# Recurrent layers of a hybrid backbone: another place for the projections, and an output product in two parts

**Profiler page.** One profiled execution on the slowest core, in us unless ns is written; L12 is line 12 of the kernel. 1 busy time (PEld: TensorE's weight loads), 2 busy tenths in 40 slices (PEclk: granted clock), 3 DMA queues, 4 the chain that ended last, 5 costly groups with the idle time before them and its releaser, 6 DMA issues.

```text
span 3641.6 us, 47104 instructions; the slowest of 8 cores (3626.4 to 3641.6 us)
## 1 busy us (share of the span) xinstructions
PE 3135.2 (86%) x16048; PEld 1422.7 (39%) x16352; DVE 1932.6 (53%) x2623; ACT 1648.5 (45%) x2133; POOL 191.3 (5%) x248
## 2 busy tenths in 40 slices
PE   1577699999997889999899998999996675899997
PEld 0232244444454434444333333444442221344443
DVE  1588654434664744444666665444444887544445
ACT  3688651122543531114777775411135878512215
POOL 1000000000000000000011000000000000000000
PEclk8788799999997899999999998999998887999999
DMA  9252425453344234543345431445342103412212
GB/s 191 32 70 35 116 47 73 67 82 45 49 83 88 36 59 69 82 67 52 61 89 86 86 74 30 67 73 82 59 99 52 24 12 62 101 24 47 38 33 93
DMA packets 239945, 239.70 MB, mean 66 GB/s; under 512 B 42848, under 2 KB 195552, under 8 KB 239712
## 3 DMA queue, kind: packets, MB, share of 16 engines
q0 software_dynamic: 171840, 163.07, 30.4%
q1 hardware_dynamic: 67872, 73.59, 7.5%
HBM read 352.88 MB, written 33.69 MB: 106 GB/s over the span
## 4 chain that ended last, share of the span: by engine, by line
PE 73%; ACT 10%; issue 7%; DVE 6%; DMA 2%; SPq 0%; DVEq 0%; ACTq 0%; POOL 0%; POOLq 0%
PE ps L839 24%; PE ps L819 22%; PE ps L520 3%; PE ps L740 3%; PE ps L567 3%; PE ps L762 3%; PE ps L497 3%; PE ps L586 2%; PE ps L525 2%; PE ps L668 2%; DVE scr L1253 1%; ACT scr L1152 1%; PE ps L799 1%; DMA wr<-w_mod 1%; PE ps L696 1%
## 5 line engine op out<-in xcount | busy, mean ns | idle before, releaser
L819 PE MATMUL ps<-h,wr 128*128 128x512 bf16 x4005 | 891.8, 379 | 45.9 <-ACT scr L1170 40.7
L839 PE MATMUL ps<-scr,wr 128*128 128x512 bf16 x4004 | 900.8, 379 | 4.9
L1170 ACT ACTIVATE scr<-ps 128x512 f32<-128x512 f32 x512 | 304.1, 595 | 1199.1 <-PE ps L819 1193.0
L1563 DVE TENSOR_TENSOR scr<-scr 128x512 bf16<-128x512 f32 x512 | 354.1, 692 | 564.6 <-ACT scr L1170 564.6
L1573 DVE SCALAR_TENSOR_TENSOR xT<-ps,mod,xT 128x512 f32<-128x512 f32 x512 | 384.3, 751 | 457.4 <-PE ps L839 455.7
L819 PEld LDWEIGHTS ps<-h,wr 128*128 128x128 bf16 x4096 | 396.5, 98 | 529.5 <-issue 60.3
L839 PEld LDWEIGHTS ps<-scr,wr 128*128 128x128 bf16 x4096 | 399.3, 98 | 479.1
L904 ACT ACTIVATE scr<-xT 128x512 bf16<-128x512 f32 x288 | 178.4, 623 | 254.8 <-DVE xT L1573 87.9
L520 PE MATMUL ps<-scr,wr 128*128 128x512 bf16 x250 | 118.8, 475 | 182.9 <-ACT xT L978 78.0
L1152 ACT ACTIVATE scr<-ps 128x1024 bf16<-128x1024 f32 (+3 forms) x256 | 218.2, 853 | 119.5 <-DVE ps L1531 67.6
L1531 DVE TENSOR_TENSOR ps<-ps,scr 128x128 f32<-128x128 f32 (+1 forms) x448 | 197.6, 493 | 131.6 <-PE ps L740 130.3
(11 more groups left out here) (124 smaller groups left out, 2804.6 us busy)
## 6 DMA issues: line engine op xcount, KB each, us to landing
wr<-w_ff POOLq DMA_DIRECT2D x64, 1024.0 KB, 8.8
wr<-w_mod POOLq DMA_DIRECT2D x40, 1024.0 KB, 11.8
xT<-xin SPq DMA_DIRECT2D x56, 256.0 KB, 9.7
scr<-w_mod POOLq DMA_DIRECT2D x8, 1024.0 KB, 15.5
scr<-fbias POOLq DMA_DIRECT2D x16, 512.0 KB, 6.0
k_out<-wr SPq DMA_DIRECT2D x32, 256.0 KB, 3.0
v_out<-wr SPq DMA_DIRECT2D x32, 256.0 KB, 3.4
xd<-xT SPq DMA_DIRECT2D x32, 256.0 KB, 3.1
```

What stands on the lines that cost most here:

```text
L819: mm = pe.matmul(ps[:, (v - 1) % 3, :], w1[:, k, (c % 4) * 128:(c % 4 + 1) * 128], h[:, k, tb * TB:(tb + 1) * TB], start=(k == 0), stop=(k ...
L839: mm = pe.matmul(ps[:, 3 + (v - 1) % 3, :], w2[:, k % 4, oc * 128:(oc + 1) * 128], hid[:, k, tb * TB:(tb + 1) * TB], start=(k == 0), stop= ...
L1170: act.activation(out=rl[(v - 1) % 2], in_=ps[:, (v - 1) % 3, :], func=AF.Relu).then_inc(s_relu, 1)
L1563: dve.tensor_tensor(out=hid[:, c, tb * TB:(tb + 1) * TB], in0=r, in1=r, op=ALU.mult).then_inc(s_hid, 1)
```

**Starting point.**

| what | value |
|---|---|
| time, median of 3 | 3641.39 us (3641.37 to 3642.81) |
| time of the profiled execution | 3643.15 us |
| its span, slowest core | 3641.6 us (cores 3626.4 to 3641.6 us) |
| busy PE / DVE / ACT | 86% / 53% / 45% of the span |
| granted clock, mean of the slowest core | 0.939 |
| 182 to 273 us (layer 0): PE, DVE, ACT busy | 64.31, 79.15, 76.16 us of 91; granted clock 0.83 |
| 2910 to 3000 us (layer 3): PE, DVE, ACT busy | 61.70, 75.12, 70.01 us of 90; granted clock 0.81 |

**Computes.**

```python
# DEPTH = 4 layers; mixer kinds by i % 3: 0 = RG-LRU, 1 = convolution module, 2 = attention
def _linear_scan(a, bx, h0):
    bx = bx.at[:, 0].add(a[:, 0] * h0)
    ...
    return h

def _lru_direction(xf, w_a, b_a, w_x, b_x, lam, h0):
    r = jax.nn.sigmoid(_block_diag(xf, w_a, b_a))
    ig = jax.nn.sigmoid(_block_diag(xf, w_x, b_x))
    log_a = -LRU_C * r * jax.nn.softplus(-lam.astype(F32))
    a = jnp.exp(log_a)
    bx = jnp.sqrt(-jnp.expm1(2.0 * log_a)) * (ig * xf)
    return _linear_scan(a, bx, h0.astype(F32))

def _lru_mixer(h, w_in, conv_w, conv_b, w_a, b_a, w_x, b_x, lam, w_out, h0):
    gate_br, rec = jnp.split(h @ w_in, 2, axis=-1)
    xf = _dwconv_centred(rec, conv_w, conv_b).astype(F32)
    hs_f = _lru_direction(xf, w_a[0], b_a[0], w_x[0], b_x[0], lam[0], h0[:, 0])
    hs_b = jnp.flip(_lru_direction(jnp.flip(xf, 1), w_a[1], b_a[1], w_x[1], b_x[1], lam[1], h0[:, 1]), 1)
    final = jnp.stack([hs_f[:, -1], hs_b[:, 0]], axis=1)
    y = (hs_f + hs_b).astype(h.dtype) * jax.nn.gelu(gate_br, approximate=True)
    return y @ w_out, final

def _trunk(x, cond, is_ctx, lru_h0, ctx_k, ctx_v, P):
    for i in range(DEPTH):
        sh1, sc1, g1, sh2, sc2, g2 = _adaln(cond, P['w_mod'][i], P['b_mod'][i])
        h = _modulate(x, sh1, sc1)
        ...
        x = x + g1 * y
        h = _modulate(x, sh2, sc2)
        x = x + g2 * _sq_relu_mlp(h, P['w_ff1'][i], P['w_ff2'][i])
```

**Patch.** Four things are moved. The projection of chunk 2 stands ahead of the first gate product. Of the later ones, blocks 0 to 2 of chunk k+3 come after the gate-branch products of chunk k, and block 3 of chunk k+2 after its gate product e = 5. In layer 0 the extra modulation products stand after the gate-branch products, and VectorE's part of them ahead of the first scan. The first six tiles of the output product go to banks 0 to 5 and are summed over blocks 0 to 6 ahead of the last scans, and over block 7 after it; the other tiles keep three banks. The three last statistics products of the norm before the layer stand together after the first projection. The residual of token block 1 is loaded early too, into the other half of `hx`.

```diff
--- before.py
+++ after.py
@@ -409,6 +409,9 @@
         def stat_bank(v):
             return {14: 5, 15: 6}.get(v, 6 + v % 2)
 
+        def out_bank(q):
+            return q if q < 6 else 3 + q % 3
+
         def applied(r, q):
 
             if r != 3:
@@ -539,36 +542,51 @@
                                            start=(kc == 0), stop=(kc == NCH - 1))
                     mm.then_inc(s_modmm, 1)
 
+            def out_part(j, q, k0, k1):
+
+                tb, oc = q // NCH, q % NCH
+                wo = wtile(('lout', j, oc // 4))[:, 0:4096].rearrange("p (k n) -> p k n", k=8)
+                w.wait_ge(*tile_ready(TILE_AT['lout', j, oc // 4]))
+                if q == 4 and k0 == 0:
+                    w.wait_ge(s_iev, 80 * j + 79)
+                for k in range(k0, k1):
+                    w.wait_ge(s_ly, 8 * j + k + 1)
+                    mm = pe.matmul(ps[:, out_bank(q), :], wo[:, k, (oc % 4) * 128:(oc % 4 + 1) * 128],
+                                   yb[:, k, tb * TB:(tb + 1) * TB], start=(k == 0), stop=(k == NCH - 1))
+                return mm
+
             def lru(l):
                 j = l // 3
                 for tb in range(NTB):
                     rec(l, 0, tb)
-                    if tb < 3:
-                        stat(2 * l, 29 + tb)
+                    if tb == 0:
+                        for q in range(32 - LAG, 32):
+                            stat(2 * l, q)
                     rec(l, 1, tb)
+                for tb in range(NTB):
+                    rec(l, 2, tb)
                 for k in range(NCH):
                     for e in range(8):
                         gate(l, k, e)
-                        if e < 4 and k + 2 < NCH:
-                            rec(l, k + 2, e)
+                        if e == 5 and 0 < k and k + 2 < NCH:
+                            rec(l, k + 2, 3)
+                    gate(l, k, 8)
+                    gate(l, k, 9)
                     if l == 0 and k < 4:
                         mod_extra(k)
-                    gate(l, k, 8)
-                    gate(l, k, 9)
+                    if k + 3 < NCH:
+                        for tb in range(3):
+                            rec(l, k + 3, tb)
+                for q in range(6):
+                    out_part(j, q, 0, 7)
                 w.wait_ge(s_ly, 8 * j + 8)
-                for tb in range(NTB):
-                    for oc in range(NCH):
-                        q = tb * NCH + oc
-                        wo = wtile(('lout', j, oc // 4))[:, 0:4096].rearrange("p (k n) -> p k n", k=8)
-                        w.wait_ge(*tile_ready(TILE_AT['lout', j, oc // 4]))
-                        if q >= 3:
-                            w.wait_ge(s_lres, 32 * j + q - 2)
-                        for k in range(NCH):
-                            mm = pe.matmul(ps[:, 3 + q % 3, :], wo[:, k, (oc % 4) * 128:(oc % 4 + 1) * 128],
-                                           yb[:, k, tb * TB:(tb + 1) * TB], start=(k == 0), stop=(k == NCH - 1))
-                        mm.then_inc(s_lo, 1)
-                        if q >= LAG:
-                            stat(2 * l + 1, q - LAG)
+                for q in range(32):
+                    if q >= 6:
+                        w.wait_ge(s_lres, 32 * j + q - 2)
+                        out_part(j, q, 0, 7)
+                    out_part(j, q, 7, 8).then_inc(s_lo, 1)
+                    if q >= LAG:
+                        stat(2 * l + 1, q - LAG)
 
             def pw1(i):
 
@@ -1322,9 +1340,9 @@
                     if k + 2 < NCH:
                         conv(l, k + 2)
                     input_gate(l, k, 1)
-                    recurrence(l, k, 0)
                     if l == 0 and k < 4:
                         mod_extra(k)
+                    recurrence(l, k, 0)
                     recurrence(l, k, 1)
                     states(l, k, 0)
                     states(l, k, 1)
@@ -1342,8 +1360,8 @@
                     for oc in range(NCH):
                         q = tb * NCH + oc
                         w.wait_ge(s_lo, 32 * j + q + 1)
-                        old = hx[:, oc, 512:1024] if tb == 0 else xs(oc, tb)
-                        dve.scalar_tensor_tensor(out=xs(oc, tb), in0=ps[:, 3 + q % 3, :],
+                        old = hx[:, oc, 512 - 512 * tb:1024 - 512 * tb] if tb < 2 else xs(oc, tb)
+                        dve.scalar_tensor_tensor(out=xs(oc, tb), in0=ps[:, out_bank(q), :],
                                                  scalar=mod[:, l, 16 + oc:17 + oc], in1=old, op0=ALU.mult,
                                                  op1=ALU.add).then_inc(s_lres, 1)
                         norm(2 * l + 1, q)
@@ -1727,10 +1745,12 @@
 
             def x_back(j, src):
                 w.wait_ge(s_imm, 80 * j + 80)
-                for c in range(NCH):
-                    sp.dma_start(out=hx[:, c, 512:1024], in_=src[:, c, 0:TB]).then_inc(s_xbk[0], 16)
+                for tb in range(2):
+                    for c in range(NCH):
+                        sp.dma_start(out=hx[:, c, 512 - 512 * tb:1024 - 512 * tb],
+                                     in_=src[:, c, tb * TB:(tb + 1) * TB]).then_inc(s_xbk[tb], 16)
                 w.wait_ge(s_ly, 8 * j + 8)
-                for tb in range(1, NTB):
+                for tb in range(2, NTB):
                     for c in range(NCH):
                         sp.dma_start(out=xs(c, tb), in_=src[:, c, tb * TB:(tb + 1) * TB]).then_inc(s_xbk[tb], 16)
```

**Predicted.** The prediction took ScalarE and VectorE to bound the recurrent layers' chunk loops, with TensorE limiting little. Its gains, 24 (layer 3 loop) + 18 (layer 0 loop) + 8 (norm) + 16 (output product) = 66 us, gave 3575 us, range 3555 to 3598 us.

**After the run.** The kernel now needs 2.3% less time.

The changed kernel took 3561.96 us in the median, against 3642.1 us before: a ratio of 0.9772, 95% interval 0.9752 to 0.9791, so about 83 us or 2.3% less. All three groups of rows shown of before have an answer in the trace of the changed kernel.

What follows compares the result with a forecast made beforehand.

Steps and rivals of the forecast that it cites:

- The bound: Recurrent layers 0 and 3: TensorE sets the pace of little; each channel chunk is a loop of ScalarE and VectorE.
- The gain of a chunk: Layer 3's chunk loop: 4 us gained in each of the six chunks with projections, 24 us in all.
- Layer 0: Layer 0's chunk loop: 2.5 us gained for each of four chunks and 4 us for two, 18 us in all.
- the way to a slower kernel that the prediction named: Projections outlast the GELU wait and delay each next chunk by 3 us net, 12 chunks, about 3660 us; slower 0.03.
- The norm ahead of the layer: Three statistics products moved ahead of three projections: 4 us gained in each layer, 8 us in all.
- The output product: Six tiles on seven of eight blocks run in the wait for the last scan: 8 us a layer, 16 us.
- the chunk terms: Gains counted for the chunk loops: 24 us in layer 3 and 18 us in layer 0.

**Why the prediction was right in direction and its sum too small.**

**The main cause.** The gain comes for nearly three quarters from the chunk loop: with the rearranged loop alone the kernel took 3584.41 us, 60 of the 83 us. In each chunk ScalarE evicts eight gate products of TensorE by tanh, in two turns of four, and later the gate-branch products by GELU. In layer 3 ScalarE's waits for gate products fell from 40.8 to 13.4 us between the first and the last GELU, and the stretch from 245.7 to 217.0 us, at unchanged busy time of ScalarE (204 and 203 us). TensorE's timeline in the kernel before shows what the projections cost there (layer 3, core 0):

```profile
2846.09 0.38 PE L520 MATMUL ps<-scr,wr 128*128 128x512 bf16 x1
...
2846.95 1.89 PE L497 MATMUL ps<-h,wr 128*128 128x512 bf16 x8
2848.68 0.38 PE L520 MATMUL ps<-scr,wr 128*128 128x512 bf16 x1
```

From one gate product to the next it is 2.59 us, 0.86 for the gate product and 1.73 for the projection. ScalarE evicts a gate product in 1.11 us, so it waits 2.59 - 1.11 = 1.48 us each time, which is the wait that its rows show. Behind the gate-branch products the projections fill TensorE's own wait for ScalarE, and the wait is gone. When two of the four projections were put back between the gate products of the changed kernel, with TensorE's work the same, ScalarE waited 2.50 and 1.48 us right behind them, and about 31 us of the gain went.

**The clock's part.** TensorE's clock is a smaller part of the gain. In layer 3 before, TensorE idled 6.9 us for the GELU and then ran its first gate products at the lower of its two levels (granted clock 0.50, which is 1.2 GHz); the projection behind them took 3.02 instead of 1.89 us, and ScalarE's first wait was 2.44 instead of 1.48 us. So 1 us or more of the 5.4 us in a chunk is the clock. In layer 0 the first gate products of four chunks ran at the upper level even before the change, and these chunks lasted 35.8 us where those of layer 3 lasted 37.5; taken as the clock's share, that is 1.7 us. Both figures are estimates from these rows. The waits of 1.48 us behind the projections, and most of the gain, were there in layer 0 all the same (see below).

**The bound.** The prediction said that the loop is ScalarE's and VectorE's and that TensorE has room. That held: between the first and the last GELU of layer 3 VectorE is busy for 196 us in both kernels too. TensorE's busy time fell from 165.8 to 155.7 us, mostly because its products ran at a higher granted clock (0.89 instead of 0.81); 13 of its 608 product records are missing in the second figure.

**The gain of a chunk: the step that missed.** It was put at 4 us, the 5.4 us of waits less an allowance of 1.4 us, on the grounds that gate products without projections between them still made ScalarE wait 0.59 and 1.1 us. A chunk of layer 3 gained 28.7 / 5 = 5.7 us instead. The allowance was read from the wrong place: those two waits lie behind a pause of TensorE and show products at the lower level of the clock (0.43 us from one to the next, granted clock 0.50). The first four gate products now come right behind three projections. On core 4 they run at the upper level, 2.4 GHz (0.22 us from one to the next, granted clock 1.00), and ScalarE waits 0.26 us in all; on core 0, at 0.26 us from one to the next, it waits 0.45 us. With chunk 0, which gained 6.2 us, layer 3's loop gave 35 us where 24 were counted.

**Layer 0: two readings missed, one against the other.** The prediction counted 2.5 us for each of four chunks: the same 4 us, less 1.5 because VectorE now waits for the modulation products ahead of its first scan. Those chunks went from 35.8 us to 31.4 to 32.1 us, 3.8 us each. The wait exists (in one chunk 1.33 us for the first addition and 0.64 us for the second) but cost nothing that shows: the chunks of layer 3, which have no modulation products, now last 31.4 to 32.1 us too. VectorE has a wait for ScalarE's square root at this place anyway (3.29 us in the kernel with the additions put back behind the scan). But there was also less to gain than the 5.4 us of layer 3. In the kernel before, the modulation products stood ahead of the gate-branch products and pushed these back, so that TensorE did not idle for the GELU. Its gate products followed at the upper clock, and ScalarE's first wait was shorter (layer 0, core 4):

```profile
213.55 1.12 ACT L978 ACTIVATE xT<-ps,hb 128x1024 f32<-128x1024 f32 x1 [0.48 <-PE ps L520]
216.14 1.11 ACT L978 ACTIVATE xT<-ps,hb 128x1024 f32<-128x1024 f32 x1 [1.47 <-PE ps L520]
218.73 1.11 ACT L978 ACTIVATE xT<-ps,hb 128x1024 f32<-128x1024 f32 x1 [1.48 <-PE ps L520]
```

These are 3.4 us, and 3.75 us in the chunk before it. With chunk 0 and the chunks behind, layer 0's loop gave 28 us, where 18 were counted.

The place of VectorE's additions of the modulation products carries the whole gain of that loop. With them put back behind the first scan TensorE waited 6.5 and 6.9 us for free banks in the two chunks read, the loop grew from 217.1 to 249.9 us (239.0 before the change), and the kernel took 3589.24 us. So the way to a slower kernel that the prediction named, projections that delay the next chunk, is real, and this one move on VectorE shuts it. Its size was added up wrongly: 3 us lost in each of 12 chunks, less the 24 us of norm and output product, is 12 us more than before, or 3654 us, and not 3660.

**The norm ahead of the layer.** 4 us a layer were counted for the last three statistics products. The difference between the rearranged loop alone and the whole change is 5.8 us in layer 3 and 3.4 us in layer 0, 9 us for 8. In layer 3 ScalarE's wait of 5.36 us for the last of them is gone.

**The output product.** 8 us a layer were counted and 7.2 us came, alone and together with the rest. The prediction took 9 us of products out of the critical stretch, which is what the rows show in the gap (9.2 to 9.3 us), and gave back 1 us for VectorE's residuals. It is TensorE's clock that took it back, and a little more. Behind 10.6 to 11.5 us of idling the six closing products ran at half clock, and so did part of the seventh tile, which took 2.84 instead of 1.89 us. On core 4 that tile began 4.4 us behind the first product after the last scan, instead of 12.4 us: 8.0 us less, of which 0.9 went in the tile itself.

**The sum.** The stages of core 4 give 34.9 + 28.0 + 9.2 + 14.5 = 86.6 us against 66 us predicted; with 3.4 us lost between the two layers this is the measured 83 us. The missing 20.6 us are the chunk terms, 10.9 in layer 3 and 10.0 in layer 0, and 1.2 in the norm, less 1.5 in the output product. The time of 3562 us lies in the stated range, 13 us under the stated 3575 us.

**What to carry to other kernels.**

Where two engines hand small tiles back and forth over two buffers, look for a third, longer piece of work in between: its length, less the slack between the two engines (here 1.73 - (1.11 - 0.86) = 1.48 us), is paid on every tile, and it belongs where its own engine waits for the other. Read the wait that remains after such a move at the clock that the new neighbours will leave, not at that of the rows before. Then follow what releases the moved work: here a two-instruction addition on VectorE, in the old order, would have turned the gain of one layer's loop into a loss.

**What the runs showed of the hardware.**

Cores 0 and 1 ran layer 3 at another pace than the other six. Between 2780 and 2940 us TensorE was busy 134.91 us on core 0 and 113.47 us on core 2, at granted clocks of 0.77 and 0.92:

```profile
2780.00:2940.00 160.00, 134.91 (x476) 51.02 (x474) 148.31 (x88) 149.72 (x110) 9.14 (x12) 0.77 0.23 27
```

```profile
2780.00:2940.00 160.00, 113.47 (x447) 44.37 (x456) 152.39 (x91) 151.28 (x112) 10.01 (x13) 0.92 0.21 29
```

Products started 0.26 us apart there in stretches where the other cores had 0.22, at a granted clock of 0.81 where they are dense (2818 to 2824 us on core 0). It cost little, as TensorE has room: 218.5 and 219.0 us for the loop instead of 217.0. The Trainium skill, page "TensorE: Matmul & The Clock Gate", Part 1, describes a peak-current limit of 13/16 of the clock, 1.95 GHz, for a whole die once three of its cores run dense matmuls. The 0.81 of core 0 is that ratio. But only two of the die's four cores show it here, and in the MLP behind it (3150 to 3250 us), where TensorE is busy for 99% of the time and more on all eight cores, every core has a granted clock of 1.00. Both differ from the page, and the measurement stands. What set it off was not tested.

The early load of token block 1 lands late. In the output stage of layer 3 VectorE on core 0 waited for it (timeline):

```profile
3039.05 2.07 DVE L1364 SCALAR_TENSOR_TENSOR xT<-ps,mod,h 128x512 f32<-128x512 f32 x3 [5.17 <-DMA h<-xd]
```

The list of transfers for that stretch, first of before and then of after:

```profile
h<-xd SPq DMA_DIRECT2D x8, 256.0 KB, 8.6
```

```profile
h<-xd SPq DMA_DIRECT2D x16, 256.0 KB, 13.8
```

Twice as many loads are issued at once beside two weight tiles of 1024 KB, and the median one lands after 13.8 instead of 8.6 us; how much of it comes from their own number and how much from the weight tiles was not tested. The Trainium skill, page "Trainium Kernel Development and Optimization", Key Constraints, says that transfers issued from the queues of different engines run on the same 16 DMA engines and interleave; the trace agrees, with both queues in flight and a longer landing. TensorE lost only 0.88 us by it on core 0, since three banks stood in between. Before the change no core waited for a load in the output stage of layer 3; now VectorE does on six of the eight cores, for 1.4 to 7.0 us. Core 1, with the longest wait, has an output stage of 75.3 us, and cores 2, 5 and 6 have 72.7 to 73.7, instead of 71.7 us. So this part of the change costs something on some cores.
